# Preparing the first pair of attention heads inside the forward scan of a hybrid attention/mLSTM layer

## The diff under test

The keys of the first pair (`ak`, five blocks) and its first q (`aqn`, `aqr`) become projections of the scan block, put among the last of them; VectorE and ScalarE each empty one head of the keys there, VectorE the q. The reordering of the rotary columns of `wq` on GpSimd moves with them. In the attention block the V blocks of the first pair go two ahead of the first score and three ahead of the third, and VectorE empties them. ScalarE runs one tiny exponential at the start of the block. Of the three output tiles of the last block one now lies in the memory of the keys.

```diff
+    Q0 = [sb("Q0%d" % a, [128, 512], BF16) for a in range(2)]
...
+    first = [("ak", b, 0) for b in range(5)] + [("aqn", 1, 0), ("aqr", 1, 0)]
+    for i, task in enumerate(first):
+        projC.insert(17 + 3 * i, task)
     projs = projA + projB + projC
-    cost = {"stk": 1, "stq": 2}
+    cost = {"stk": 1, "stq": 2, "ak": 1, "aqn": 2, "aqr": 2}
...
+        mine = ("a", "v") if kind == "ak" else ("v",) if kind in ("kr", "aqn", "aqr") else ("a",)
...
+                    if n == len(projA) + len(projB) + 12:
+                        for c in range(2):
+                            e.wait_ge(d_wq[2 * c + 1], 32)
+                            W = wq[:, c, :, 128:256].rearrange("p t (a s n) -> p t a s n", a=2, s=2)
+                            for to, fr in SWAP:
+                                eng.tensor_copy(out=W[:, :, :, 1, to:to + 8], in_=W[:, :, :, 0, fr:fr + 8]).then_inc(p_wq, 1)
...
+                if kind == "ak":
+                    e.wait_ge(d_wkv, 32)
+                    e.wait_ge(v_nrm, n_q(4))
+                    eng.matmul(bk[:, 0:N], lhsT=wkv[:, 0, 0:2, :].rearrange("p a n -> p (a n)"), rhs=kvnT[:, t0:t0 + N], start=True,
+                               stop=True).then_inc(t_pj, 1)
+                    return
+                if kind in ("aqn", "aqr"):
+                    lo = 0 if kind == "aqn" else 128
...
+                    for c in range(2):
+                        m = eng.matmul(bk, lhsT=wq[:, c, 0, lo:lo + 128], rhs=qnT[:, c, 0:512], start=(c == 0), stop=(c == 1))
                     m.then_inc(t_pj, 1)
...
+                if kind == "ak":
+                    eng.activation(out=Kh[1][0:64, t0:t0 + N], in_=bk[64:128, 0:N], func=AF.Copy).then_inc(a_pj, 1)
+                    return
...
+                elif kind == "ak":
+                    e.wait_ge(t_pj, g + 1)
+                    eng.tensor_copy(out=Kh[0][0:64, t0:t0 + N], in_=bk[0:64, 0:N]).then_inc(v_pj, 1)
+                elif kind == "aqn":
+                    e.wait_ge(t_pj, g + 1)
+                    eng.tensor_copy(out=Q0[0][0:64, :], in_=bk[0:64, :])
+                    eng.tensor_copy(out=Q0[1][0:64, :], in_=bk[64:128, :]).then_inc(v_pj, 1)
+                elif kind == "aqr":
...
+                    for a in range(2):
+                        r = slice(64 * a, 64 * a + 64)
+                        m = eng.tensor_tensor(out=Q0[a][64:128, :], in0=bk[r, :], in1=rope2[r, 0:512], op=ALU.mult)
+                    m.then_inc(v_pj, 1)
...
-    Qp = [[sbx(sa, "Q%d%d" % (i, a), [128, 512], BF16) for a in range(2)] for i in range(2)]
+    Qp = [Q0, [sbx(sa, "Q1%d" % a, [128, 512], BF16) for a in range(2)]]
+    warm = sbx(sa, "warm", [128, 1])
...
-    for i in range(5):
-        add("k", 0, i)
-    add("qn", 0, 0)
-    add("qr", 0, 0)
     for g in range(18 * 16 + 2):
         P, r = g // 18, g % 18
-        if g == 2:
-            for i in range(5):
-                add("v", 0, i)
+        for i in ((0, 1), (), (2, 3, 4))[g] if g < 3 else ():
+            add("v", 0, i)
         if P < 16:
             steps.append(("score", g))
...
+            eng.activation(out=warm[:], in_=ones_f[:, 0:1], func=AF.Exp)
             for what, n in steps:
-                if what == "aux" and aux[n][0] in ("k", "v") and aux[n][1] == 0:
-                    auxiliary(n)
-                elif what == "score":
+                if what == "score":
...
-                if aux[i][0:2] == ("v", 0):
-                    return
...
-    xo = [sbx(so, "xo%d" % i, [128, D]) for i in range(3)]
+    xo = [sbx(so, "xo%d" % i, [128, D]) for i in range(2)] + [Kh[0][:, 0:2 * D].bitcast(F32)]
```

More of the change, by code:

```diff
@@ L609, in build_nc @@
     for kind, b, f in projs:
-        w = "v" if kind == "kr" else "a"
-        np_[w] += 1
-        pfree.append((w, np_[w]))
+        mine = ("a", "v") if kind == "ak" else ("v",) if kind in ("kr", "aqn", "aqr") else ("a",)
+        for w in mine:
+            np_[w] += 1
+        pfree.append((mine[-1], np_[mine[-1]]) if kind != "ak" else ("av", (np_["a"], np_["v"])))
     pno = {k: g for g, k in enumerate(projs)}
@@ L652, in build_nc @@
     d_wom, d_wzm = sem("d_wom"), sem("d_wzm")
+    p_wq = sem("p_wq")
     d_wq, d_wkv = [sem("d_wq%d" % i) for i in range(4)], sem("d_wkv")
@@ L760, in project @@
                     w, val = pfree[g - 2]
-                    e.wait_ge(a_pj if w == "a" else v_pj, val)
+                    if w == "av":
+                        e.wait_ge(a_pj, val[0])
+                        e.wait_ge(v_pj, val[1])
+                    else:
+                        e.wait_ge(a_pj if w == "a" else v_pj, val)
                 if kind in ("stk", "stq"):
@@ L767, in project @@
                                        stop=c in (1, 2))
+                    m.then_inc(t_pj, 1)
+                    return
[7 more added lines that the diff above has]
+                    lo = 0 if kind == "aqn" else 128
+                    for k in range(4):
+                        e.wait_ge(d_wq[k], 32)
+                    e.wait_ge(p_wq, 8)
+                    for c in range(2):
+                        m = eng.matmul(bk, lhsT=wq[:, c, 0, lo:lo + 128], rhs=qnT[:, c, 0:512], start=(c == 0), stop=(c == 1))
                     m.then_inc(t_pj, 1)
@@ L853, in project @@
                 bk = PB[g % 2]
-                if kind == "kr":
+                if kind in ("kr", "aqn", "aqr"):
                     return
                 e.wait_ge(t_pj, g + 1)
+                if kind == "ak":
+                    eng.activation(out=Kh[1][0:64, t0:t0 + N], in_=bk[64:128, 0:N], func=AF.Copy).then_inc(a_pj, 1)
+                    return
                 if kind in ("kv", "q"):
@@ L947, in project @@
                                       op=ALU.add).then_inc(v_rope, 1)
+                elif kind == "ak":
[6 more added lines that the diff above has]
+                elif kind == "aqr":
+                    e.wait_ge(t_pj, g + 1)
+                    for i in range(4):
+                        e.wait_ge(d_rope2[i], 16)
+                    for a in range(2):
+                        r = slice(64 * a, 64 * a + 64)
+                        m = eng.tensor_tensor(out=Q0[a][64:128, :], in0=bk[r, :], in1=rope2[r, 0:512], op=ALU.mult)
+                    m.then_inc(v_pj, 1)
                 elif kind == "stk":
@@ L1088, in build_nc @@
     ano = {k: i for i, k in enumerate(aux)}
[L1090 to L1094, removed]
+    vdone = list(range(1, len(aux) + 1))
     d_wout, d_kn, t_out = sem("d_wout"), sem("d_kn"), sem("t_out")
@@ L1102, in build_nc @@
     v_nmr = sem("v_nmr")
-    p_set2, p_wq = sem("p_set2"), sem("p_wq")
-    t_aux, v_aux, a_aux = sem("t_aux"), sem("v_aux"), sem("a_aux")
+    p_set2 = sem("p_set2")
+    t_aux, v_aux = sem("t_aux"), sem("v_aux")
     t_sc, a_exp, t_pv = sem("t_sc"), sem("a_exp"), sem("t_pv")
@@ L1143, in _ @@
             e = Eng(eng)
[L1144 to L1148, removed]
             for i in range(2):
@@ L1245, in auxiliary @@
                     e.wait_ge(v_aux, vdone[i - 2])
-                    e.wait_ge(a_aux, adone[i - 2])
                 if kind == "mix":
@@ L1274, in score @@
                 hp = P // 4
-                if P % 4 == 0:
+                if P % 4 == 0 and P:
                     e.wait_ge(v_aux, vdone[ano["k", hp, 4]])
-                    e.wait_ge(a_aux, 5)
                 e.wait_ge(d_kr, 48)
@@ L1280, in score @@
                     e.wait_ge(d_kn, 64)
-                e.wait_ge(v_aux, vdone[ano["qr", hp, P % 4]])
+                if P:
+                    e.wait_ge(v_aux, vdone[ano["qr", hp, P % 4]])
                 e.wait_ge(a_exp, g - 1)
@@ L1293, in product @@
                     e.wait_ge(v_aux, vdone[ano["v", hp, 4]])
-                    e.wait_ge(a_aux, 10)
                     e.wait_ge(p_set2, 2)
@@ L1366, in auxiliary @@
                     e.wait_ge(t_sc, 72 * (hp - 1))
-                    m = eng.tensor_copy(out=Kp[hp % 2][0][0:64, t0:t0 + N], in_=bk[0:64, 0:N])
-                    if hp:
-                        m = eng.tensor_copy(out=Kp[hp % 2][1][0:64, t0:t0 + N], in_=bk[64:128, 0:N])
+                    eng.tensor_copy(out=Kp[hp % 2][0][0:64, t0:t0 + N], in_=bk[0:64, 0:N])
+                    m = eng.tensor_copy(out=Kp[hp % 2][1][0:64, t0:t0 + N], in_=bk[64:128, 0:N])
                 elif kind == "v":
```

## What the kernel has to compute

```python
def mla_project(q_a, kv_a, k_r, g_qa, w_qb, g_kva, w_kvb):
    q = (rms_norm(q_a, g_qa) @ w_qb).reshape(b, t, H_A, DN_A + DR_A)      # 64 + 32 per head
    kv = (rms_norm(kv_a, g_kva) @ w_kvb).reshape(b, t, H_A, DN_A + DV_A)  # 64 + 64 per head
    return q[..., :DN_A], q[..., DN_A:], kv[..., :DN_A], k_r, kv[..., DN_A:]

# attention of one block of queries (rope applied to qr and kr)
s = einsum('bqhd,bkhd->bhqk', qn, kn) + einsum('bqhr,bkr->bhqk', qr, kr)
p = softmax(s * scale)
o = einsum('bhqk,bkhd->bqhd', p, v)

# mLSTM: backward and forward chunkwise scans over chunks, then
y = concat([att * silu(z_a), (layer_norm(sigmoid(o_m) * h) * mh_g + skip * xc) * silu(z_m)]) @ w_out
h_new = layer_norm(ALPHA * h + gate * y) * ln_g + ln_b
```

## The kernel as it stood

| | us |
|---|---|
| median of 3 runs | 710.9 (710.58 to 711.33) |
| the profiled execution | 710.9 |
| its span on the slowest core (core 6) | 709.4 |
| spans of the eight cores | 700.7 to 709.4 |
| TensorE matmul busy | 597.9 (84%) |
| VectorE busy | 475.5 (67%) |
| ScalarE busy | 476.2 (67%) |
| GpSimd busy | 324.5 (46%) |
| attention exponentials, 288 of 1.021 us | 277.5 busy, 15.0 idle before them |

### Profiler output for the unedited kernel

How to read it: one execution, slowest core, us unless ns; L and a number is a source line. 1 busy time by engine, 2 the same in 40 slices (tenths; PEclk the granted TensorE clock), 3 DMA queues, 4 the chain that set the end, 5 groups by cost and what they waited for, 6 DMA issues and landing times. The chain is left out here.

```text
span 709.4 us, 12729 instructions; the slowest of 8 cores (700.7 to 709.4 us)
## 1 busy us (share of the span) xinstructions
PE 597.9 (84%) x3671; PEld 292.5 (41%) x3735; DVE 475.5 (67%) x1113; ACT 476.2 (67%) x726; POOL 324.5 (46%) x341
## 2 busy tenths in 40 slices
PE   0454889786679999996999999999999999998991
PEld 0342445643335555552344344434444333343440
DVE  2747863357766567775488678877887666566893
ACT  1201664545455466664899999999999999934563
POOL 5000000043234422214155665666777777714998
PEclk9997999789999999997899999999999999999996
DMA  8997651130019330008750000002333333118843
GB/s 180 201 154 217 135 85 35 37 56 1 1 12 151 20 62 1 1 2 60 131 81 1 31 1 1 1 1 86 111 114 115 116 119 116 61 35 301 286 180 148
DMA packets 31026, 61.15 MB, mean 86 GB/s; under 512 B 9680, under 2 KB 16848, under 8 KB 30768
## 3 DMA queue, kind: packets, MB, share of 16 engines
q1 hardware_dynamic: 15088, 46.21, 21.4%
q0 software_dynamic: 15872, 14.14, 14.3%
HBM read 57.71 MB, written 15.73 MB: 104 GB/s over the span
## 5 line engine op out<-in xcount | busy, mean ns | idle before, releaser
L1347 ACT ACTIVATE PT<-pair 128x1024 bf16<-128x1024 f32 x288 | 277.5, 1021 | 15.0 <-PE pair L1285 12.4
L1301 PE MATMUL pair<-PT,Vp 128*128 128x512 bf16 x566 | 169.3, 379 | 0.7 <-ACT PT L1347 0.3
L1285 PE MATMUL pair<-Q,Kh 128*128 128x512 bf16 x283 | 85.7, 384 | 3.3 <-DVE Q L1385 2.2
L1285 PE MATMUL pair<-Q,Kn 128*128 128x512 bf16 x280 | 83.7, 377 | 1.1 <-ACT PT L1347 0.4
L1301 PEld LDWEIGHTS pair<-PT,Vp 128*128 128x128 bf16 x576 | 55.5, 97 | 69.8 <-issue 2.2
L893 ACT ACTIVATE Cs<-Cst,Et 128x129 bf16<-128x129 f32 x128 | 41.1, 394 | 55.5 <-DVE Cst L974 55.5
L697 POOL TENSOR_TENSOR Vw<-Vtm,wt 128x516 bf16<-128x516 bf16 x36 | 37.6, 1047 | 73.0 <-PE pair L821 72.1
L786 PE MATMUL pair<-uT,WBb 128*128 128x512 bf16 x244 | 59.6, 384 | 0.8 <-issue 0.2
L1518 PE MATMUL pair<-wout,ycatT 128*128 128x512 bf16 x219 | 53.6, 385 | 0.4 <-issue 0.2
L1407 DVE RECIPROCAL rden<-rden 128x512 f32<-128x512 f32 x16 | 53.5, 3343 | 0.0
L279 PE MATMUL pair<-uT,rope 128*128 128x512 bf16 (+1 forms) x155 | 36.8, 396 | 15.5 <-ACT xmT L430 10.3
(11 more groups left out here) (227 smaller groups left out, 1116.9 us busy)
## 6 DMA issues: line engine op xcount, KB each, us to landing
xres<-x SPq DMA_DIRECT2D x16, 512.0 KB, 3.5
out<-xo SPq DMA_DIRECT2D x15, 512.0 KB, 2.7
res_scratch<-xres SPq DMA_DIRECT2D x14, 512.0 KB, 3.3
xin<-res_scratch SPq DMA_DIRECT2D x12, 512.0 KB, 5.1
ycatT<-w_ada POOLq DMA_DIRECT2D x4, 1024.0 KB, 28.3
extra<-x SPq DMA_DIRECT2D x6, 512.0 KB, 9.6
Kh<-x SPq DMA_DIRECT2D x6, 512.0 KB, 11.1
qnT<-x SPq DMA_DIRECT2D x4, 512.0 KB, 5.2
```

The source lines that it names most:

```text
L1285: m = eng.matmul(SC[g % 2][:, 512 * k:512 * k + 512], lhsT=Kp[hp % 2][a][:, kt * 128:kt * 128 + 128], rhs=Qp[P % 2][a][:], start=True, sto ...
L1301: m = eng.matmul(ACC[a], lhsT=Vp[hp % 2][:, kt, 64 * a:64 * a + 128], rhs=PT[g % 3][:, k, :], start=(kt == 0), stop=(kt == NT - 1))
L1347: eng.activation(out=PT[n % 3][:].rearrange("p k t -> p (k t)"), in_=SC[n % 2][:], func=AF.Exp, scale=ATT_SCALE).then_inc(a_exp, 1)
```

## Timing with the edit

The changed kernel takes 725.1 us (median of 4 runs, 724.35 to 728.45) against 711.1 us: 1.02 times the kernel before, 95% interval 1.0182 to 1.0219. It is 14 us slower. The profiled execution has a span of 723.4 us on core 1, the slowest; the eight cores lie between 712.6 and 723.4 us, where they lay between 700.7 and 709.4.

The account below looks back on a forecast made before the run. At the seam nothing was taken as saturated, every engine walking one chain; steady attention starting at 329.4 instead of 338.6 gains 9.2 us, less 0.7 for GpSimd, giving 702.4 us, range 699.8 to 705.6.

Parts of the forecast that it names:

- The chain at the seam: Between scans and attention: keys and q leave the chain before the first score; steady attention begins 9.2 us earlier (338.6 to 329.4).
- The cost in the scan: In the scan, where TensorE is full: added matmuls cost 2.0 us, stalls 0.5 us; most VectorE tasks should fit its idle time.
- GpSimd's loads: At the start of attention: GpSimd's first preparation waits on loads that start no earlier; 0.7 us taken off the gain.
- The other side that was named: Scan and seam: VectorE's 5.9 us and the 2.0 us exposed, late V stalling attention 3 us; near 713 us; slower given 0.04.

## Looking back

### Why the prediction was wrong

The forecast was 702.4 us (699.8 to 705.6); measured were 725.1, on the other side of 711.1. It had three terms.

**The chain at the seam: right.** Keys and q were to leave the path between the scan and the first score, and steady attention was to come 9.2 us earlier although the block began 2.5 us later, 11.7 us together. On core 1 the 21st exponential ended 5.9 us earlier in a block that began 6.1 us later: 12.0 us.

**The cost in the scan: right in kind, mis-sized.** It was put at 2.0 us of matmuls and 0.5 us of stalls. Measured are 6.1 us, for the same stretch of the scan on core 1 as for the start of the attention block on average: 3.2 us more of busy TensorE and 2.9 us more of idle. The matmuls were priced by columns at the rate of a run of eight, 0.24 us each; in the trace the added tasks are single matmuls (0.38 us for 512 columns) and pairs (0.59 us), and TensorE waits for PSUM banks between them. VectorE, feared as the limit, was not: its 5.9 us more, as priced, left it idle for 9.5 us of the 44.4 us stretch.

**GpSimd's loads: the step that failed.** The forecast took off 0.7 us for "GpSimd, whose first preparation waits on loads that start no earlier". In its place stood a standstill of attention of 20.4 us on core 1, 10.1 to 20.4 us over the cores. Two things were missed.

First, GpSimd runs its program in order. Its first two preparations for the output block wait for two 512 KB rows from memory (the first is called gA), and behind them stands the variance of the first mix, the mLSTM half's normalisation of one chunk. VectorE waits for that, and TensorE for VectorE, before it may go on with scores. Before the change the preparations were done 3.3 us ahead of need on core 1 and 0 to 4.9 us over the cores, so their long waits were free. A wait that costs nothing has a margin, and the forecast didn't compute it, though it moved the need, counted from the start of the block, some 12 us earlier (15.9 us instead of 27.8).

Second, the loads did start otherwise. With the copies of `wq`'s columns (1.46 us) gone from the block, GpSimd issued the 2 MB load of the output weights (wout) 1.5 us sooner, now ahead of gA. That row took 17.5 to 31.3 us instead of 9.3 to 17.1.

The main cause of the measured outcome is thus GpSimd's wait for the rows, standing in its program ahead of the variance. With these preparations moved behind the first mixes, and the first row still 16.7 to 32.7 us on its way, the kernel took 706.4 us: 18.7 us less than the changed kernel, and 0.9928 of the kernel before.

The later rows and the earlier need share that loss about equally. The order of issue made gA late: with wout alone issued first, the kernel before went to 720.3 us, 8.9 us more. With wout put behind gA the changed kernel took 716.0 us, and with it delayed by 2 us 717.9 us. That gave 7 to 9 us back, and gA came after 9 to 17 us as before the change. The second row was then about as late as it had been (15.6 to 24.5 us against 18.2 to 23.3), and for the earlier need that was too late: it held GpSimd for up to 12 and 15 us, and 10 to 11 us of the 18.7 stayed.

**The other side that was named was not the one that came.** VectorE's work in the scan and a late V were to end near 713 us. V was emptied without a stall of that kind (on core 1 the second to seventh exponentials waited at most 0.4 us each), and the scan's loss was TensorE's.

The 5.0 us that the kernel with moved preparations gains on the kernel before agree with the two terms that remain: 12.0 us won at the seam, less 6.1 us in the scan, make 5.9.

### What to carry to other kernels

When a stage is made to start earlier, list every in-order engine that has a wait for a load in its program ahead of something this stage needs, and compute the margin: when the load lands, when the need comes, before and after. An idle time that "costs nothing" is such a margin; it is spent by an earlier consumer and by a later load alike, here about 12 us by the one and 14 us by the other, against a margin of 0 to 4.9 us. Work that is taken off an engine that also issues loads moves their order; keep large loads that are needed late behind the small ones that are needed soon, and put the operations that wait for rows behind those that others wait for.

### What the runs showed of the hardware

The time of the first 512 KB row hung on about 2 us of issue order: 9.3 to 17.1 us when issued 1.1 us ahead of a 2 MB load from another queue, 17.5 to 31.3 us when issued 0.35 to 1.5 us behind it; on core 1 row and load took 30.4 us each. The order of issue alone doesn't settle it: with the load delayed by 2 us, the second row of the same queue went out 1.4 to 1.5 us ahead of it on four cores, behind the first row, and took 22.2 to 24.5 us. The Trainium skill, page "DMA: Bandwidth & Descriptors", section "Issuing engines are not separate DMA queues", says that transfers begun by the sync and gpsimd engines run on the same 16 DMA engines and interleave; the traces agree in that a load of one queue slows a row of the other (9.2 to 15.0 us where the load was issued only after the row had landed, 17.5 to 31.3 us behind it). The same page of the Trainium skill, section "Queues, rings and completion order", says that a DMA engine takes turns between its queues packet by packet. An estimate by that rule: the row, with a quarter of the bytes, lands well ahead of the large load. That is so on five cores of the changed kernel (core 2: 20.5 against 37.1 us), while on cores 0, 1 and 6 row and load came within 0.2 us of the same latency (25.8 and 25.6, 30.4 and 30.4, 31.3 and 31.3 us), which that rule alone doesn't give. The measurement decides; why those three cores differ stays open. They are the three on which a 4 KB store, just ahead of the row in its queue, was itself issued 0.45 us or more behind the load; it took 25.8 to 31.4 us. Where it went out 0.2 to 0.3 us ahead of the load, on cores 2, 3, 4 and 7, it took 9.8 to 14.5 us.
